# Merge weights, branch outputs and merge gates stored in long rows for each partition

### What does this kernel compute?

```python
# D_MODEL = 2048, SEQ = 2048, POOL_WIDTH = RWKV_WIDTH = 1024
for l in range(DEPTH):                       # DEPTH = 2
    ...
    proj = h @ w_in[l]
    u_a, z_a, shifted, gate_a, gate_b = jnp.split(proj, split_in, axis=-1)
    ...
    y_a = y_a * pool_scale[l] * jax.nn.silu(z_a)             # (b, s, 1024), pooling branch
    ...
    y_b = (o + bonus.reshape(bsz, s, RWKV_WIDTH)) * jax.nn.silu(z_b)   # (b, s, 1024), RWKV-7 branch

    merged = (jax.nn.sigmoid(gate_a) * (y_a @ w_br_a[l])
              + jax.nn.sigmoid(gate_b) * (y_b @ w_br_b[l]))
    out = merged @ w_out[l]

    x = x + gate[:, None] * rmsnorm(out, g_post[l])
```

### What was edited?

The host lays w_out and the branch weights out by column block of 512, then by partition, so that a partition's values of a block are one row in DRAM. sgT and yabT become tensors of token blocks in which a partition's data of a block lie in one row; for the gates, a row holds the tokens of gate a and then of gate b for one column block of 128. One transfer then fetches both gates, into one tile of which z.gga and z.ggb are the halves. The loads of weights and of Y have the same number and sizes as before.

```diff
-    w_bra = din("w_br_a", [2, 1024, D])
-    w_brb = din("w_br_b", [2, 1024, D])
-    w_out = din("w_out", [2, D, D])
+    w_bra = din("w_br_a", [2, 4, 128, 8 * W])
+    w_brb = din("w_br_b", [2, 4, 128, 8 * W])
+    w_out = din("w_out", [2, 4, 128, 16 * W])
...
-    sgT = nc.dram_tensor("sgT", [2 * D, NT], BF16, kind="Internal").ap()
-    yabT = nc.dram_tensor("yabT", [D, NT], BF16, kind="Internal").ap()
+    sgT = nc.dram_tensor("sgT", [4, 16, 128, 2 * W], BF16, kind="Internal").ap()
+    yabT = nc.dram_tensor("yabT", [4, 128, 16 * W], BF16, kind="Internal").ap()
...
-        z.gga = [A.take([128, W], BF16) for _ in range(4)]
-        z.ggb = [A.take([128, W], BF16) for _ in range(4)]
+        z.ggx = [A.take([128, 2 * W], BF16) for _ in range(4)]
+        z.gga, z.ggb = ([x[:, i_ * W:(i_ + 1) * W] for x in z.ggx] for i_ in range(2))
...
# dve_merge
-                e.tensor_tensor(out=z.m1, in0=pa, in1=z.gga[it % 4], op=ALU.mult)._wait_ge(S("lg%d" % (it % 4)), 32 * (it // 4 + 1))
+                e.tensor_tensor(out=z.m1, in0=pa, in1=z.gga[it % 4], op=ALU.mult)._wait_ge(S("lg%d" % (it % 4)), 16 * (it // 4 + 1))
...
# load_Y
         for hf in range(2):
             e.dma_start(out=Z[l].Y[tb][:, hf * 8:hf * 8 + 8, :],
-                        in_=yabT[hf * HF:(hf + 1) * HF, tb * W:(tb + 1) * W].rearrange("(kt p) t -> p kt t", p=128)).then_inc(S("Y%d" % tb), 16)
+                        in_=yabT[tb, :, hf * 8 * W:(hf + 1) * 8 * W].rearrange("p (kt t) -> p kt t", t=W)).then_inc(S("Y%d" % tb), 16)
...
# load_ab
-        va = w_bra[l].rearrange("(kt p) n -> p kt n", p=128)
-        vb_ = w_brb[l].rearrange("(kt p) n -> p kt n", p=128)
+        va, vb_ = (w_[l, cgp].rearrange("p (kt n) -> p kt n", n=W) for w_ in (w_bra, w_brb))
         dst = Z[l].wab[cgp % 2]
         for q2 in range(2):
-            e.dma_start(out=dst[:, q2 * 4:q2 * 4 + 4, :], in_=va[:, q2 * 4:q2 * 4 + 4, cgp * 512:(cgp + 1) * 512]).then_inc(S("wch%d" % (cgp % 2)), 16)
+            e.dma_start(out=dst[:, q2 * 4:q2 * 4 + 4, :], in_=va[:, q2 * 4:q2 * 4 + 4, :]).then_inc(S("wch%d" % (cgp % 2)), 16)
...
# pool_merge, ld_o
+            vo = w_out[l, n].rearrange("p (kt n) -> p kt n", n=W)
             for q4 in range(4):
-                e.dma_start(out=z.wo[n][:, q4 * 4:(q4 + 1) * 4, :], in_=vo[:, q4 * 4:(q4 + 1) * 4, n * 512:(n + 1) * 512]).then_inc(S("wch2" if n == 0 else "pw%d" % (n - 1)), 16)
+                e.dma_start(out=z.wo[n][:, q4 * 4:(q4 + 1) * 4, :], in_=vo[:, q4 * 4:(q4 + 1) * 4, :]).then_inc(S("wch2" if n == 0 else "pw%d" % (n - 1)), 16)
...
# sp_main, a store of the RWKV branch; sp_ev stores the pooling branch in the same way
-                    e.dma_start(out=yabT[HF + p * 128:HF + (p + 1) * 128, tb * W:(tb + 1) * W], in_=m.yo[n % 2]).then_inc(S("yst%d" % (n % 2)), 16)
+                    e.dma_start(out=yabT[tb, :, (8 + p) * W:(9 + p) * W], in_=m.yo[n % 2]).then_inc(S("yst%d" % (n % 2)), 16)
...
# sp_ev, a store of a gate
-            e.dma_start(out=sgT[g.a * 128:(g.a + 1) * 128, tsl], in_=m.st[g.nst % 2]).then_inc(S("stm%d" % (g.nst % 2)), 16)
+            e.dma_start(out=sgT[g.tb, g.a % 16, :, (g.a // 16) * W:(g.a // 16 + 1) * W], in_=m.st[g.nst % 2]).then_inc(S("stm%d" % (g.nst % 2)), 16)
...
# sp_merge
-                e.dma_start(out=z.gga[it % 4], in_=sgT[c * 128:(c + 1) * 128, sl]).then_inc(S("lg%d" % (it % 4)), 16)
-                e.dma_start(out=z.ggb[it % 4], in_=sgT[D + c * 128:D + (c + 1) * 128, sl]).then_inc(S("lg%d" % (it % 4)), 16)
+                e.dma_start(out=z.ggx[it % 4], in_=sgT[tb, c]).then_inc(S("lg%d" % (it % 4)), 16)
...
+def _wide(w):
+
+    w = np.asarray(w, np.float32)
+    k_ = w.shape[1] // 128
+    return np.ascontiguousarray(w.reshape(2, k_, 128, 4, W).transpose(0, 3, 2, 1, 4)).reshape(2, 4, 128, k_ * W)
...
-        "w_br_a": np.ascontiguousarray(inp["w_br_a"], np.float32),
-        "w_br_b": np.ascontiguousarray(inp["w_br_b"], np.float32),
-        "w_out": np.ascontiguousarray(inp["w_out"], np.float32),
+        "w_br_a": _wide(inp["w_br_a"]),
+        "w_br_b": _wide(inp["w_br_b"]),
+        "w_out": _wide(inp["w_out"]),
```

More of the change, by code:

```diff
@@ L2016, in load_Y @@
             e.dma_start(out=Z[l].Y[tb][:, hf * 8:hf * 8 + 8, :],
-                        in_=yabT[hf * HF:(hf + 1) * HF, tb * W:(tb + 1) * W].rearrange("(kt p) t -> p kt t", p=128)).then_inc(S("Y%d" % tb), 16)
+                        in_=yabT[tb, :, hf * 8 * W:(hf + 1) * 8 * W].rearrange("p (kt t) -> p kt t", t=W)).then_inc(S("Y%d" % tb), 16)
     def load_ab(e, l, cgp):
-        va = w_bra[l].rearrange("(kt p) n -> p kt n", p=128)
-        vb_ = w_brb[l].rearrange("(kt p) n -> p kt n", p=128)
+        va, vb_ = (w_[l, cgp].rearrange("p (kt n) -> p kt n", n=W) for w_ in (w_bra, w_brb))
         dst = Z[l].wab[cgp % 2]
         for q2 in range(2):
-            e.dma_start(out=dst[:, q2 * 4:q2 * 4 + 4, :], in_=va[:, q2 * 4:q2 * 4 + 4, cgp * 512:(cgp + 1) * 512]).then_inc(S("wch%d" % (cgp % 2)), 16)
-            e.dma_start(out=dst[:, 8 + q2 * 4:12 + q2 * 4, :], in_=vb_[:, q2 * 4:q2 * 4 + 4, cgp * 512:(cgp + 1) * 512]).then_inc(S("wch%d" % (cgp % 2)), 16)
+            e.dma_start(out=dst[:, q2 * 4:q2 * 4 + 4, :], in_=va[:, q2 * 4:q2 * 4 + 4, :]).then_inc(S("wch%d" % (cgp % 2)), 16)
+            e.dma_start(out=dst[:, 8 + q2 * 4:12 + q2 * 4, :], in_=vb_[:, q2 * 4:q2 * 4 + 4, :]).then_inc(S("wch%d" % (cgp % 2)), 16)
     def pool_merge(e, l):
         z = Z[l]
-        vo = w_out[l].rearrange("(kt p) n -> p kt n", p=128)
         def ld_o(n):
+            vo = w_out[l, n].rearrange("p (kt n) -> p kt n", n=W)
             for q4 in range(4):
-                e.dma_start(out=z.wo[n][:, q4 * 4:(q4 + 1) * 4, :], in_=vo[:, q4 * 4:(q4 + 1) * 4, n * 512:(n + 1) * 512]).then_inc(S("wch2" if n == 0 else "pw%d" % (n - 1)), 16)
+                e.dma_start(out=z.wo[n][:, q4 * 4:(q4 + 1) * 4, :], in_=vo[:, q4 * 4:(q4 + 1) * 4, :]).then_inc(S("wch2" if n == 0 else "pw%d" % (n - 1)), 16)
         def used(cgp, tb):
@@ L2111, in sp_ev @@
             dt_ = 2 * g.a + g.b
-            e.dma_start(out=yabT[dt_ * 128:(dt_ + 1) * 128, tsl], in_=m.st[g.nst % 2]).then_inc(S("stm%d" % (g.nst % 2)), 16)
+            e.dma_start(out=yabT[g.tb, :, dt_ * W:(dt_ + 1) * W], in_=m.st[g.nst % 2]).then_inc(S("stm%d" % (g.nst % 2)), 16)
     def sp_merge(e, l):
@@ L2121, in sp_merge @@
                 c = cgp * 4 + cb
-                sl = slice(tb * 512, (tb + 1) * 512)
                 if it >= z.base + 4:
                     e.wait_ge(S("mrg"), it - 3)
-                e.dma_start(out=z.gga[it % 4], in_=sgT[c * 128:(c + 1) * 128, sl]).then_inc(S("lg%d" % (it % 4)), 16)
-                e.dma_start(out=z.ggb[it % 4], in_=sgT[D + c * 128:D + (c + 1) * 128, sl]).then_inc(S("lg%d" % (it % 4)), 16)
+                e.dma_start(out=z.ggx[it % 4], in_=sgT[tb, c]).then_inc(S("lg%d" % (it % 4)), 16)
                 it += 1
```

### Where does the old version spend its time?

One profiled execution on the slowest core, in us unless ns is written; L12 is line 12 of the kernel. 1 busy time (PEld: TensorE's weight loads), 2 busy tenths in 40 slices (PEclk: granted clock), 3 DMA queues, 4 the chain that ended last, 5 costly groups with the idle time before them and its releaser, 6 DMA issues.

```text
span 3963.9 us, 109625 instructions; the slowest of 8 cores (3943.6 to 3963.9 us)
## 1 busy us (share of the span) xinstructions
PE 3505.4 (88%) x45300; PEld 1796.5 (45%) x45300; DVE 2559.9 (65%) x6384; ACT 1708.0 (43%) x3430; POOL 209.3 (5%) x359
## 2 busy tenths in 40 slices
PE   2588888899999999997999998888789999999978
PEld 2344444444455555554444444444444554454433
DVE  4457677766666666663465785677777776776434
ACT  2434444445455455543100444545455565565001
POOL 1000000000000000001100000000000000000100
PEclk9899999999999999998999999999999999999989
DMA  9912111133434333427677344122133232233794
GB/s 229 166 28 45 38 33 39 30 69 68 76 73 94 69 80 74 87 60 129 170 145 152 142 146 99 38 43 46 30 58 63 44 59 54 51 64 61 161 169 145
DMA packets 168082, 339.57 MB, mean 86 GB/s; under 512 B 17920, under 2 KB 114464, under 8 KB 159136
## 3 DMA queue, kind: packets, MB, share of 16 engines
q0 software_dynamic: 78960, 183.39, 27.7%
q1 hardware_dynamic: 88624, 149.16, 12.0%
HBM read 431.96 MB, written 71.32 MB: 127 GB/s over the span
## 4 chain that ended last, share of the span: by engine, by line
PE 73%; ACT 8%; DVE 8%; issue 5%; DMA 4%; another core or an unknown queue 1%; DVEq 0%; POOL 0%; SPq 0%; ACTq 0%; POOLq 0%
PE pb L107 50%; PE pF L107 11%; PE pR L107 10%; DMA big<-w_ada 3%; PE pR L110 2%; ACT big L1249 2%; DVE big L1747 2%; ACT big L1251 2%; ACT big L1168 1%; ACT big L1167 1%; DMA big<-sgT 1%; ACT big L1286 1%; DVE big L1768 1%; DVE big L1728 0%
## 5 line engine op out<-in xcount | busy, mean ns | idle before, releaser
L107 PE MATMUL pb<-big 128*128 128x512 bf16 (+1 forms) x10448 | 2438.9, 379 | 172.5 <-ACT big L1253 64.4
L107 PEld LDWEIGHTS pb<-big 128*128 128x128 bf16 x10448 | 933.9, 99 | 1268.1 <-issue 148.0
L107 PE MATMUL pF<-big 64*64 64x64 bf16 (+2 forms) x16176 | 628.0, 211 | 36.7 <-DMA big<-w_out 10.5
L107 PE MATMUL pR<-big 64*64 64x64 bf16 (+1 forms) x13168 | 512.3, 205 | 58.6 <-DVE big L1601 22.1
L107 PEld LDWEIGHTS pF<-big 64*64 64x64 bf16 (+1 forms) x16176 | 392.2, 110 | 260.5 <-issue 102.6
L107 PEld LDWEIGHTS pR<-big 64*64 64x64 bf16 (+1 forms) x13168 | 326.2, 109 | 315.3 <-issue 198.8
L1728 DVE TENSOR_TENSOR big<-big 128x512 f32<-128x512 f32 x224 | 154.9, 692 | 242.2 <-ACT big L1258 177.2
L1548 DVE SCALAR_TENSOR_TENSOR big<-pR,big 128x64 bf16<-128x64 f32 x512 | 143.0, 279 | 222.6 <-PE pR L107 216.9
L1167 ACT ACTIVATE big<-pF 128x512 bf16<-128x512 f32 x256 | 152.3, 595 | 275.0 <-PE pF L107 274.8
L1519 DVE TENSOR_TENSOR big<-pF,big 128x512 bf16<-128x512 f32 x256 | 176.1, 688 | 125.8 <-PE pF L107 125.0
L1286 ACT ACTIVATE big<-pb 128x512 f32<-128x512 f32 x240 | 143.7, 599 | 193.1 <-PE pb L107 191.9
(11 more groups left out here) (219 smaller groups left out, 3678.0 us busy)
## 6 DMA issues: line engine op xcount, KB each, us to landing
big<-w_in POOLq DMA_DIRECT2D x162, 512.0 KB, 6.1
big<-w_ada POOLq DMA_DIRECT2D x96, 512.0 KB, 9.4
big<-x SPq DMA_DIRECT2D x32, 1024.0 KB, 10.0
sgT<-big SPq DMA_DIRECT2D x192, 128.0 KB, 2.4
big<-sgT SPq DMA_DIRECT2D x192, 128.0 KB, 6.9
big<-w_out POOLq DMA_DIRECT2D x32, 512.0 KB, 36.1
xmid<-big SPq DMA_DIRECT2D x16, 1024.0 KB, 4.7
yabT<-big SPq DMA_DIRECT2D x96, 128.0 KB, 2.1
```

The source lines that it names most:

```text
L107: return self._carry(self.e.matmul(out, lhsT, rhs, start=start, stop=stop))
```

### What were the times without the change?

| | before |
|---|---|
| time, median of 3 runs | 3977.83 us (3975.64 to 4028.22) |
| profiled execution: its own time | 3965.44 us |
| profiled execution: span of its slowest core | 3963.9 us (cores: 3943.6 to 3963.9) |
| granted TensorE clock, mean of a core | 0.960 to 0.966 |
| TensorE matmul busy | 3505.4 us (88%) |
| VectorE busy | 2559.9 us (65%) |
| ScalarE busy | 1708.0 us (43%) |
| DMA packets, bytes | 168082, 339.57 MB |
| of these GpSimd's queue (q0) | 78960 packets, 183.39 MB, 27.7% of 16 engines' span |
| of these the hardware queue (q1) | 88624 packets, 149.16 MB, 12.0% |

### What happened to the run time?

New time over old: 0.998, so close to no change.

| | before | after |
|---|---|---|
| time, median of 21 runs | 3975.64 us | 3969.99 us |
| ratio of after to before, 95% interval | | 0.998 (0.997 to 0.9989) |
| profiled execution: its slowest core | 3963.9 us | 3963.9 us |
| profiled execution: mean of the 8 cores | 3955.6 us | 3949.2 us |
| DMA packets | 168082 | 128145 |

The change makes the kernel 0.2% faster, some 8 us (4 to 12). The slowest core of the two profiled executions ends at the same time by chance: after, that is core 6, whose main stage of layer 1 (from the last output tile of layer 0 to the first merge multiplication) took 1312.4 us, and the other seven took 1297.8 to 1301.9 us. On the mean of the eight cores, layer 1's merge starts at the same time in both, at 3701.3 and 3701.5 us.

What follows compares the result with a forecast made beforehand. TensorE was taken to set the pace in a layer's merge; 9 of 21 us of waits, perhaps 3 us of slow matmuls and some 2 us at the first tile, about 14 us off 3978, gave 3964 us (3947 to 3981).

Steps and rivals of the forecast that it cites:

- 9 us earlier: Layer 1: the loads of w_out and the last branch block, some 90 us, end about 9 us earlier, cutting TensorE's 21 us of waits.
- 11% more bytes per full set of engines: DMA while w_out loads: long rows move at 209 GB/s for a full set of engines against 187, an estimate.
- perhaps 3 us of slow matmuls behind them: Layer 1, TensorE: matmuls slowed by the clock after the waits for w_out give back perhaps 3 us.
- some 2 us at the first tile: Layer 1, first gated tile: one gate transfer in place of two, 6.9 us to landing each, gives some 2 us.
- The rival on the other side: In the merge, long weight packets hold up gate packets; some 35 of 96 gate loads 1 us late give about 4013 us.
- layer 0 has next to nothing to gain: Layer 0's merge: TensorE waits about 1 us for the first gated tile and never for w_out.
- the kernel's time would hardly move: Whole kernel: a time within 2% of before was given a chance of 0.96.

### Why the prediction came close, and which of its steps missed

**The main cause.** In layer 1 the output product waits for w_out, and the last packet of w_out sets the end of the kernel: from it to the first output tile it was 9.2 to 9.6 us in every kernel that waited for w_out, and from there to the end 106.0 us. The change brings that packet 6.8 us forward (from 138.9 to 132.1 us after the first merge multiplication of layer 1), TensorE's waits for w_out fall from 20.5 to 14.7 us, and the kernel is 0.2% faster, 8 us of 3976 with an interval of 4 to 12. The packet comes earlier because a long packet costs less per byte: from the first issue of w_out to its last packet the same 17.0 MB (w_out, gates, x) moved at 197 GB/s before and at 213 after. With w_out in packets of 512 B the last packet came at 145.2 us, with 1 KB at 138.9 us, and with weights and gates in long rows at 132.1 us; with the weights laid out unbroken in DRAM but in 1 KB packets it came at 141.0 us, so placement is not what does it. With the gates and branch outputs alone in long rows it came at 136.1 us, so that 2.8 of the 6.8 us come with the gates' packets and 4.0 with the weights'. These parts are told apart by the traces, one profiled execution for each kernel; by its time the kernel with the gates' half alone (0.9983, 0.9972 to 0.9994) cannot be told from the whole change (0.998, 0.997 to 0.9989).

**The size of the gain.** 3964 us was forecast, in a range of 3947 to 3981, and 3970 us was measured; the sum had 14 us and the ratio gives 8. Three terms were off.

- The step "9 us earlier" for w_out, from an estimate of 11% more bytes per full set of engines: the right mechanism, and it measured 6.8 us. The estimate divided each rate by the DMA share, as if the share would stay. It fell with the packets' cost (108 to 94 ns per KB): a share over 1 means that packets overlap, and while w_out was loaded it went from 1.08 to 1.01. The rate itself rose by 7.9%, and these bytes took 80.2 us in place of 86.3.
- The step "perhaps 3 us of slow matmuls behind them" counted the same time twice. The 1.2 GHz stretches lie between the waits, and what TensorE loses in them it would have waited for the next quarter of w_out. Only the group after the last wait counts, and the constant 9.2 to 9.6 us shows that it did not change.
- The step "some 2 us at the first tile" from one gate transfer in place of two: the wait there fell from 3.7 to 3.2 us, half a microsecond.

**The rival on the other side.** The prediction held that queues might share an engine packet by packet, so that long weight packets hold up the gates, and priced it at 4013 us. The mechanism is real, and the prediction's own sum left it out. With long weight rows alone the kernel took 1.0063 times the time of before, 25 us more: gates got 36.9 GB/s beside 147.7 for the weights, a quarter, as 1 KB stands to 4 KB, and needed 76. The merge of layer 0 grew from 213.2 to 232.7 us. What keeps the changed kernel from this is the part that the prediction valued at 2 us, the two gates in one row: with gate packets of 2 KB beside 4 KB for the weights, the gates got 67.4 GB/s beside 136.1. (With only the branch outputs put back into short rows nothing of this changed, so it is the gates' rows that do it.) That is still short of 76, so that in the last third of layer 1's merge a block takes 3.6 to 3.75 us in place of 3.45 us (waits for gates 25.9 us over that merge, 12.2 before). It costs TensorE nothing: its waits for VectorE there are 3.2 us (3.7 before), and w_out, not the merge, sets the end. That the six PSUM banks cover the lag is read from this, not tried. So the two halves depend on each other: without the gates' half, the weights' half loses 25 us.

**What it valued rightly.** That layer 0 has next to nothing to gain (its merge went from 213.2 to 214.5 us), and that the kernel's time would hardly move. The Trainium skill's page "DMA: Bandwidth & Descriptors", section "Queues, rings and completion order", states the turn-taking by packets; 147.7 against 36.9 GB/s agrees with it, with one row for a packet.

### What carries over to other kernels?

Row length sets two things at once: the cost per byte (132 ns per KB in 512 B packets, 94 in 4 KB) and the share that a queue gets of full engines. Before lengthening the rows of a bulk load, look for a small transfer with a deadline on another queue, and work out its share from the two packet lengths; lengthen its rows as well, or stop where both are equal: weights in 2 KB beside gates in 2 KB had w_out as early as 4 KB did, with a third of the gate waits (the kernel's time was the same within the intervals, 0.9985 beside 0.998). And where a chain of waits is fed by one stream, price the landing of the last piece, and do not add what happens between the waits.

### What did the hardware show that was not expected?

- Two queues on full DMA engines divided them as the lengths of single rows, to two digits: 147.7 to 36.9 GB/s for 4 KB beside 1 KB, and 136.1 to 67.4 for 4 KB beside 2 KB.
- In the kernel before, w_out was itself on the short side for a while: from about 101 to 109 us after the first merge multiplication the first loads of x and of the output's scale, in rows of 8 KB, moved at 261 GB/s, and w_out, in rows of 1 KB, at 36. So they pass ahead of the last packets of w_out, which set the end. What holding them back would give was not tried.
- A load of 128 KB for a column block's gate took 26.1 us from issue to landing under these conditions, where the median of such loads in the kernel before is 6.9 us.
- Rows of 2 KB taken from DRAM at a distance of 8 KB were as fast as unbroken stretches (108 and 110 ns a packet).
